# Order of the seven block products in the fused gate/up stage of an fp32 macaron layer

## The chip, the cores and the metric

The kernel runs on one core of one Trainium2 chip. The metric is the device time of one execution in microseconds (us); lower is better. The time before is the median of 3 runs.

## What is computed

One layer of a streaming encoder on 512 frames of width 1024, all in fp32: a half-weighted SwiGLU feed-forward, a mixing stage (a state-space group beside a pooling group), a second half-weighted SwiGLU and a last norm. The change touches the two feed-forwards alone, and of these the gate and up products:

```python
def swiglu(h, w_gate, w_up, w_down):
    return (jax.nn.silu(h @ w_gate) * (h @ w_up)) @ w_down

x = x + 0.5 * swiglu(rms_norm(x, ffn1_norm[i]), ffn1_w_gate[i], ffn1_w_up[i], ffn1_w_down[i])
...
x = x + 0.5 * swiglu(rms_norm(x, ffn2_norm[i]), ffn2_w_gate[i], ffn2_w_up[i], ffn2_w_down[i])
```

The hidden width is 2816, so 22 tiles of 128 columns in each feed-forward.

## The kernel before

Every engine's program is written out by hand, and engines meet on semaphores. An fp32 product is made of three products of fp32r halves: each weight block is split into a high part (ScalarE, ACT, a copy) and a low part (VectorE, DVE, a subtraction), the moving side too, and TensorE (PE) runs high x high, high x low, low x high (lines 1681 to 1683 for the products below, 1616 to 1618 and 1699 to 1701 for others).

**Items.** A feed-forward is a list of items, and PE takes them strictly in order. Some tiles are done directly (4 in the first feed-forward, 2 in the second). The others go two tiles at a time as a *quad*: the gate and up blocks of two tiles, with the inner dimension halved (2 x 512) and the frames halved (2 x 256), are multiplied in seven block products instead of eight, by Winograd's scheme. There are 9 quads in the first feed-forward (2, 4 and 3, in three groups of tiles) and 10 in the second (3, 4 and 3); eight "down" items follow each group. A quad that follows another in its group is called chained; 13 of the 19 are.

**The seven parts.** `A11` and `A12` use weight blocks as they came from memory (raw) and parts of the normed input. `SUM1` to `SUM4` use sums of weight blocks, that DVE makes (`first_sum` to `fourth_sum`, lines 1113, 1123, 1129, 1135); `A22` is raw with combined inputs. `SUM1`, `SUM2`, `SUM3` and `A22` read the combined inputs `thi`/`tlo`, the others the normed input `xfhi`/`xflo`. A part is 24 matmuls of 128x256. The parts' numbers, set in line 87, are the order in which PE runs them.

**Banks and who empties them.** For quad q, `A11`, `SUM2`, `SUM3` and `A22` go to bank q%2 and add to what is there; `SUM1` and `SUM4` go to bank 2, `A12` to bank 3. A running sum that is needed has to be copied out before the next part adds to the same bank. ACT does that in `copy_product` (line 756) three times in a quad: after `A11` (semaphore `p1_read`), after `SUM1` (`p5_read`) and after `SUM2` (`u2_read`). PE's side of it, in `product`:

```python
                bank = PB[{SUM1: 2, SUM4: 2, A12: 3}.get(part, q % 2)]
                opens = part in (A11, SUM1, A12)
...
                if part == SUM2:
                    pe.wait_ge(p1_read, q + 1)
                if part == SUM3:
                    pe.wait_ge(u2_read, q + 1)
                if part == SUM4:
                    pe.wait_ge(p5_read, q + 1)
                if part == A22:
                    pe.wait_ge(c22_done, q + 1)
                pe.wait_ge(w_hi, n + 1)
                pe.wait_ge(w_lo, n + 1)
```

Then DVE adds a bank to each copy (`gather`, line 1142, while PE is at `SUM3`, `SUM4`, `A22`), GpSimd (POOL) scales the gates (line 611), ACT applies SiLU (`silu_even`, `silu_odd`, lines 762 and 768), DVE multiplies (`act_even`, `act21`, `act22`, lines 1154, 1160, 1167; `gate21`, line 1147), and ACT and DVE split the result (`split_act`, line 777; `act_low`, line 1080). What comes after the last product of a quad is done beside the first parts of the next one.

**Order on ACT and DVE.** Each walks the same list of items. In item n, ACT does the copies that are written for this part, then SiLU of the odd tile, then converts the weights of item n+3 (line 708, four buffers, so it waits until PE has finished item n-1), then the rest. DVE does gathers, sums and the low parts of item n+2 (line 1047), then the rest of the quad before.

Of the kernel before, what the change touches and what calls it, by code (L numbers as in the profile page):

```python
# [83 lines left out]


PARTS = 7
A11, SUM1, SUM2, A12, SUM3, SUM4, A22 = range(PARTS)
QUADS = []


# [87 lines left out]
def token_major(f, it):  # L178

    return f == 1 and it.group == 2 and it.d >= DK - LAST  # L180
# [42 lines left out]
def build(nc, t, out):  # L223
    with ExitStack() as ctx:
# [464 lines left out]
        def _(act):  # L689
# [60 lines left out]
            def copy_product(q, part, i, bank, ready, reader):  # L750

                act.wait_ge(unit_done, QUADS[q].base + part + 1)
                if q >= 2:
                    act.wait_ge(reader, q - 1)
                act.wait_ge(t_lo, KH * (QUADS[q].ffn + 1))
                act.activation(post[:, q % 2, i, :], PB[bank][:, :], ACT.Copy).then_inc(ready, 1)

            def silu_even(q):
                act.wait_ge(r11_ready, q + 1)
                act.wait_ge(r12_ready, q + 1)  # L760
                gate = post[:, q % 2, 0:3:2, 0:HALF]
                act.activation(gate, gate, ACT.Silu).then_inc(silu0, 1)

            def silu_odd(q):
                act.wait_ge(r22_ready, q + 1)
                act.wait_ge(r21_ready, q + 1)
                gate = post[:, q % 2, 1:4:2, 0:HALF]
                act.activation(gate, gate, ACT.Silu, scale=-1.0).then_inc(silu1, 1)
# [10 lines left out]
            def ffn(f, last):  # L779

                items, m0 = ITEMS[f], START[f]
                converted = m0 + RING + 2 * (f == 0)
                for r, it in enumerate(items):
                    n = m0 + r
                    before = items[r - 1] if r else None
                    q = it.quad
                    chained = it.kind == "product" and QUADS[q].chained
                    if it.kind == "product" and it.part == SUM1:
                        copy_product(q, A11, 0, q % 2, p1_read, act0_ready)
                    if it.kind == "product" and it.part == SUM2:  # L790
                        copy_product(q, SUM1, 1, 2, p5_read, act22_ready)
                    if it.kind == "product" and it.part == A12:
                        copy_product(q, SUM2, 2, q % 2, u2_read, act0_ready)
                    if chained and it.part == SUM1:
                        silu_odd(q - 1)
                    if before is not None and before.kind == "direct":
                        direct_post(f, before)
                    if converted <= n + 3 < M_FFN2 + len(FFN2):
                        convert(n + 3)
                    if chained and it.part == A11:  # L800
                        silu_even(q - 1)
                    if chained and it.part == SUM2:
                        split_act(q - 1, 0)
                    if chained and it.part == SUM3:
                        split_act(q - 1, 1)
                    if f == 0 and it.kind == "direct" and RING <= it.raw < RING + KH - 1:
                        combination_hi(0, it.raw - RING + 1)
                    if f and it.kind == "direct" and it.raw == 0:
                        combination_hi(1, KH - 1)
                    if it.kind == "down" and it.d == 0:  # L810
                        silu_even(q)
                        silu_odd(q)
                        split_act(q, 0)
                        split_act(q, 1)
                    if it.kind == "down" and it.group == 2 and it.d:
                        last(it.d - 1)
# [141 lines left out]
            for g in range(4):  # L958
                for d in range(2):
                    q, tile = 2 * g + d, U_ORDER[2 * g + d]  # L960
# [69 lines left out]
        def _(dve):  # L1030
# [45 lines left out]
            def act_low(f, tile, e):  # L1076

                dve.wait_ge(act_hi, FT * f + tile + 1)
                local = tile % UB
                dve.tensor_tensor(actlo[:, cols(local)], act32[:, e, :], acthi[:, cols(local)].bitcast(F32),  # L1080
                                  ALU.subtract).then_inc(act_lo, 1)
# [19 lines left out]
            def combine_low(f, j):  # L1101
                dve.wait_ge(t_hi, KH * f + j + 1)
                dve.tensor_tensor(tlo[:, :, j, :], t32[:, j, :, :], thi[:, :, j, :].bitcast(F32),
                                  ALU.subtract).then_inc(t_lo, 1)
# [45 lines left out]
            def act_even(q):  # L1150

                dve.wait_ge(silu0, q + 1)
                both = post[:, q % 2, 0:3:2, :]
                dve.tensor_tensor(act32[:, 0, :].rearrange("p (h s) -> p h s", h=2), both[:, :, 0:HALF],
                                  both[:, :, HALF:S], ALU.mult).then_inc(act0_ready, 1)
# [42 lines left out]
            def ffn(f, last):  # L1198

                items, m0 = ITEMS[f], START[f]  # L1200
                converted = m0 + RING + 2 * (f == 0)
                for r, it in enumerate(items):
                    n = m0 + r
                    before = items[r - 1] if r else None
                    q = it.quad
                    product = it.kind == "product"
                    chained = product and QUADS[q].chained
                    if chained and it.part == A11:
                        gate21(q - 1)
                    if it.kind == "down" and it.d == 0:  # L1210
                        gate21(q)
                    if product and it.part == SUM1:
                        fourth_sum(q)
                    if product and it.part == SUM3:
                        gather(q, A12, 0, 3, p1_read, c11_done)
                    if product and it.part == SUM4:
                        gather(q, SUM3, 1, q % 2, p5_read, c22_done)
                    if product and it.part == A22:
                        gather(q, SUM4, 2, 2, u2_read, c12_done)
                    if before is not None and before.kind == "direct":  # L1220
                        direct_post(f, before, n - 1)
                    if before is not None and before.kind == "down" and not token_major(f, before):
                        update(f, before.group, before.d, last)
                    if starts_quad(n + 3):
                        first_sum(ffn_item(n + 3).quad)
                    if starts_quad(n + 2):
                        second_sum(ffn_item(n + 2).quad)
                    if converted <= n + 2 < M_FFN2 + len(FFN2):
                        convert(n + 2)
                    if before is not None and before.kind == "direct" and before.part:  # L1230
                        act_low(f, before.tile, before.tile % 2)
                    if f == 0 and it.kind == "direct" and it.raw >= RING:
                        j = it.raw - RING
                        if j == 0:
                            combine(0, 2, R_N1)
                        combine_low(0, j)
                        if j == 1:
                            combine(0, 3, R_N1)
                    if f and it.kind == "direct" and it.raw:
                        combine_low(1, it.raw)  # L1240
                    if chained and it.part == SUM1:
                        act_even(q - 1)
                    if chained and it.part == SUM2:
                        act_low(f, QUADS[q - 1].tile, 0)
                        act21(q - 1)
                    if chained and it.part == A12:
                        act22(q - 1)
                    if chained and it.part == SUM4:
                        act_low(f, QUADS[q - 1].tile + 1, 1)
                    if starts_quad(n + 1):  # L1250
                        third_sum(ffn_item(n + 1).quad)
                    if it.kind == "down" and it.d == 0:
                        act_even(q)
                        act21(q)
                        act22(q)
                        act_low(f, QUADS[q].tile, 0)
                        act_low(f, QUADS[q].tile + 1, 1)
# [251 lines left out]
            for g in range(4):  # L1509
                for d in range(2):  # L1510
                    q, tile = 2 * g + d, U_ORDER[2 * g + d]
# [516 lines left out]
```

## Time and profile before

| | us |
|---|---|
| median of 3 runs | 986.85 (986.82 to 986.89) |
| the profiled execution, its time | 986.68 |
| its span, first to last instruction | 985.0 |
| PE busy | 976.0 (99%) |
| DVE busy | 756.1 (77%) |
| ACT busy | 481.0 (49%) |
| POOL busy | 204.0 (21%) |

PE is busy for nearly the whole span, and the profile's chain of work that ended last is PE for 97%. Matmuls are pipelined and their ends are modelled, so a matmul of 276 ns starts some 113 ns after the one before it: time lost on PE is read from the starts of matmuls, not from their lengths. "Idle before" in a row is the time that the engine stood still just ahead of an instruction, and the name behind the arrow is who ended it.

### The profile page before, as it was taken

How to read it: one execution, taken by the hardware profiler on the slowest of the kernel's cores; microseconds unless marked ns; L12 is line 12 of the kernel's file. 1: busy time of each engine (PE TensorE's matmuls, PEld its weight loads, DVE VectorE, ACT ScalarE, POOL GpSimd, SP SyncE). 2: the span in 40 equal slices, each digit the busy share in tenths (PEclk: the TensorE clock that was granted, in tenths of full speed). 3: DMA queues.
4: the chain of work that ended last, by engine and by line, in shares of the span. 5: the costliest groups of instructions: out<-in, count | busy, mean ns of one | idle time of the engine just before them, and what ended most of it. 6: DMA issues, size and time to landing. Idle time of an engine off the chain costs nothing.

```text
span 985.0 us, 15298 instructions
## 1 busy us (share of the span) xinstructions
PE 976.0 (99%) x6074; PEld 863.2 (88%) x6074; DVE 756.1 (77%) x921; ACT 481.0 (49%) x670; POOL 204.0 (21%) x172
## 2 busy tenths in 40 slices
PE   9999999999999999999999999999999999999997
PEld 7799889998999878878788878889988999889986
DVE  5888578985698788765579796798966899568964
ACT  6655225552355556664455753545532565325543
POOL 1003002220032222222064361201210223002321
PEclk9999999999999999999999999999999999999999
DMA  9516314562133343434443132263452335513312
GB/s 267 148 58 163 106 32 112 141 154 87 37 109 92 86 129 87 129 92 125 145 130 108 52 99 86 76 160 86 127 154 63 87 94 156 136 43 87 113 38 87
DMA packets 192270, 105.42 MB, mean 107 GB/s; under 512 B 4052, under 2 KB 189496, under 8 KB 192200
## 3 DMA queue, kind: packets, MB, share of 16 engines
q1 hardware_dynamic: 191528, 103.40, 37.7%
q10 hardware_dynamic: 672, 1.05, 0.3%
q8 instruction: 49, 0.80, 0.3%
q14 instruction: 21, 0.17, 0.1%
HBM read 102.30 MB, written 2.13 MB: 106 GB/s over the span
## 4 chain that ended last, share of the span: by engine, by line
PE 97%; DVE 1%; ACT 1%; issue 1%; DVEq 0%; POOL 0%; POOLq 0%
PE bank L1681 12%; PE bank L1683 12%; PE bank L1682 12%; PE bank L1616 9%; PE bank L1618 9%; PE bank L1617 9%; PE bank L1700 8%; PE bank L1701 8%; PE bank L1699 8%; PE bank L1842 1%; PE bank L1771 1%; PE bank L1849 1%; PE bank L1765 1%; PE bank L1768 1%; PE bank L1829 0%
## 5 line engine op out<-in xcount | busy, mean ns | idle before, releaser
L611 POOL TENSOR_TENSOR post<-post,rstd 128x256 f32<-128x256 f32 x57 | 93.1, 1632 | 516.3 <-DVE post L1142 516.3
L1681 PE MATMUL bank<-thi,w_hi_part 128*128 128x256 f32 x608 | 167.8, 276 | 0.0
L1682 PE MATMUL bank<-tlo,w_hi_part 128*128 128x256 f32 x608 | 167.8, 276 | 0.0
L1683 PE MATMUL bank<-thi,w_lo_part 128*128 128x256 f32 x608 | 167.8, 276 | 0.0
L1052 DVE TENSOR_TENSOR w_lo_part<-w_raw,w_hi_part 128x1024 fp32r<-128x1024 f32 (+1 forms) x102 | 129.8, 1274 | 18.3 <-ACT w_hi_part L699 16.1
L1699 PE MATMUL bank<-acthi,w_hi_part 128*128 128x512 f32 x340 | 132.7, 390 | 0.0
L1701 PE MATMUL bank<-acthi,w_lo_part 128*128 128x512 f32 x340 | 132.3, 389 | 0.0
L1700 PE MATMUL bank<-actlo,w_hi_part 128*128 128x512 f32 x340 | 132.3, 389 | 0.0
L1681 PE MATMUL bank<-xfhi,w_hi_part 128*128 128x256 f32 x418 | 115.6, 277 | 0.0
L1682 PE MATMUL bank<-xflo,w_hi_part 128*128 128x256 f32 x418 | 115.5, 276 | 0.0
L1683 PE MATMUL bank<-xfhi,w_lo_part 128*128 128x256 f32 x418 | 115.4, 276 | 0.0
L708 ACT ACTIVATE w_hi_part<-w_raw 128x1024 fp32r<-128x1024 f32 x76 | 80.3, 1057 | 71.8 <-PE bank L1683 36.8
L1682 PEld LDWEIGHTS bank<-tlo,w_hi_part 128*128 128x128 f32 x608 | 114.1, 188 | 0.0
L1683 PEld LDWEIGHTS bank<-thi,w_lo_part 128*128 128x128 f32 x608 | 114.1, 188 | 0.0
L1681 PEld LDWEIGHTS bank<-thi,w_hi_part 128*128 128x128 f32 x608 | 114.1, 188 | 0.0
L712 ACT ACTIVATE w_hi_part<-w_raw 128x1024 fp32r<-128x1024 f32 (+1 forms) x56 | 55.9, 998 | 105.2 <-PE bank L1701 69.9
L1047 DVE TENSOR_TENSOR w_lo_part<-w_raw,w_hi_part 128x1024 fp32r<-128x1024 f32 x76 | 106.1, 1403 | 0.0
L1183 DVE SCALAR_TENSOR_TENSOR upd<-bank,rstd 128x512 f32<-128x512 f32 x46 | 31.8, 690 | 89.4 <-PE bank L1701 89.4
L1616 PE MATMUL bank<-xmhi,w_hi_part 128*128 128x512 f32 x252 | 98.7, 392 | 0.0
L1618 PE MATMUL bank<-xmhi,w_lo_part 128*128 128x512 f32 x252 | 98.2, 390 | 0.0
L1617 PE MATMUL bank<-xmlo,w_hi_part 128*128 128x512 f32 x252 | 98.1, 389 | 0.0
L708 ACT ACTIVATE w_hi_part<-wsum 128x1024 fp32r<-128x1024 f32 x57 | 60.3, 1058 | 74.5 <-PE bank L1683 39.4
(293 smaller groups left out, 2081.9 us busy)
## 6 DMA issues: line engine op xcount, KB each, us to landing
w_raw<-in_ffn_w_gate SPq DMA_DIRECT2D x42, 512.0 KB, 4.0
w_raw<-in_ffn_w_up SPq DMA_DIRECT2D x42, 512.0 KB, 5.1
w_raw<-in_ffn_w_down SPq DMA_DIRECT2D x32, 512.0 KB, 5.1
w_raw<-in_w_in SPq DMA_DIRECT2D x29, 512.0 KB, 3.8
w_raw<-in_w_out SPq DMA_DIRECT2D x16, 512.0 KB, 4.0
w_raw<-in_ffn_w_down SPq DMA_DIRECT2D x16, 384.0 KB, 4.3
decay<-acs_rows SPq DMA_DIRECT2D x16, 256.0 KB, 4.6
out<-xtok SPq DMA_DIRECT2D x4, 512.0 KB, 2.6
```

The costliest lines, as they stand in the source:

```text
L708: act.activation(split(whi, n), weight(q, it.part), ACT.Copy).then_inc(w_hi, 1)
L1047: dve.tensor_tensor(split(wlo, n), weight(it.quad, it.part), split(whi, n).bitcast(F32), ALU.subtract).then_inc(w_lo, 1)
L1052: dve.tensor_tensor(wlo[:, slot(n), 0:blocks], raw[:, src, 0:blocks], whi[:, slot(n), 0:blocks].bitcast(F32), ALU.subtract).then_inc(w_lo, 1)
L1616: pe.matmul(bank, w, h, start=first and n == 0, stop=False)
L1617: pe.matmul(bank, w, l, start=False, stop=False)
L1618: mm = pe.matmul(bank, wl, h, start=False, stop=last and n == blocks - 1)
L1681: pe.matmul(out, w, hi, start=opens and e == 0 and k == 0, stop=False, skip_group_check=True)
L1682: pe.matmul(out, w, lo, start=False, stop=False, skip_group_check=True)
L1683: mm = pe.matmul(out, wl, hi, start=False, stop=end, skip_group_check=True)
L1699: pe.matmul(bank, whi[:, s, k, :], h, start=first and k == ks[0], stop=False)
L1700: pe.matmul(bank, whi[:, s, k, :], l, start=False, stop=False)
L1701: mm = pe.matmul(bank, wlo[:, s, k, :], h, start=False, stop=last and k == ks[-1])
```

## The change

`A12` moves from the fourth place of a quad to the second. PE's order goes from `A11, SUM1, SUM2, A12, SUM3, SUM4, A22` to `A11, A12, SUM1, SUM2, SUM3, SUM4, A22`. Banks, waits, weight sums and the instructions themselves stay as they are. What ACT and DVE do is hung on other parts:

```diff
 PARTS = 7
-A11, SUM1, SUM2, A12, SUM3, SUM4, A22 = range(PARTS)
+A11, A12, SUM1, SUM2, SUM3, SUM4, A22 = range(PARTS)
 QUADS = []
@@ ScalarE, ffn
-                    if it.kind == "product" and it.part == SUM1:
+                    if it.kind == "product" and it.part == A12:
                         copy_product(q, A11, 0, q % 2, p1_read, act0_ready)
                     if it.kind == "product" and it.part == SUM2:
                         copy_product(q, SUM1, 1, 2, p5_read, act22_ready)
-                    if it.kind == "product" and it.part == A12:
+                    if it.kind == "product" and it.part == SUM3:
                         copy_product(q, SUM2, 2, q % 2, u2_read, act0_ready)
-                    if chained and it.part == SUM1:
+                    if chained and it.part == A12:
                         silu_odd(q - 1)
...
-                    if chained and it.part == SUM2:
+                    if chained and it.part == SUM1:
                         split_act(q - 1, 0)
@@ VectorE, ffn
+                    if chained and it.part == A12:
+                        act_even(q - 1)
                     if chained and it.part == SUM1:
-                        act_even(q - 1)
+                        act_low(f, QUADS[q - 1].tile, 0)
                     if chained and it.part == SUM2:
-                        act_low(f, QUADS[q - 1].tile, 0)
                         act21(q - 1)
-                    if chained and it.part == A12:
                         act22(q - 1)
```

On PE, the first quad of the first feed-forward, from the end of `SUM2` on (`thi`/`tlo` into bank 0), in the program before; a row is a line of the code, what it writes and reads, and in brackets the semaphores that it waits for:

```order
L1681 MATMUL bank0<-thi_60,w_hi_part 128x256
L1682 MATMUL bank0<-tlo_61,w_hi_part 128x256
L1683 MATMUL bank0<-thi_60,w_lo_part 128x256
L1681 MATMUL bank3<-xfhi_49,w_hi_part 128x256 [waits w_lo,w_hi,act_ready]
...
L1683 MATMUL bank3<-xfhi_49,w_lo_part 128x256
L1681 MATMUL bank0<-thi_60,w_hi_part 128x256 [waits w_lo,w_hi,u2_read]
```

The same place in the changed program, from the start of `SUM2` to the start of `SUM3`:

```order
L1681 MATMUL bank0<-thi_60,w_hi_part 128x256 [waits w_lo,w_hi,p1_read]
L1682 MATMUL bank0<-tlo_61,w_hi_part 128x256
...
L1683 MATMUL bank0<-thi_60,w_lo_part 128x256
L1681 MATMUL bank0<-thi_60,w_hi_part 128x256 [waits w_lo,w_hi,u2_read]
```

The 24 matmuls of `A12` into bank 3 stood between `SUM2` and `SUM3`; now the row that waits for `u2_read` follows the last matmul of `SUM2`, and both are on bank 0.

On ACT, a chained quad from its item `A12` (after) or `SUM1` (before) to the conversion for the next quad's `A11`. Before:

```order
L756 ACTIVATE post<-bank 128x512 [waits t_lo,act0_ready,unit_done]
L768 ACTIVATE post<-post 128x2x256 [waits r21_ready,r22_ready]
L708 ACTIVATE w_hi_part<-w_raw 128x1024 [waits sum3_ready,unit_done]
L756 ACTIVATE post<-bank 128x512 [waits t_lo,act22_ready,unit_done]
L708 ACTIVATE w_hi_part<-wsum 128x1024 [waits sum4_ready,unit_done]
L777 ACTIVATE acthi<-act_57 128x512 [waits act0_ready]
L756 ACTIVATE post<-bank 128x512 [waits t_lo,act0_ready,unit_done]
L708 ACTIVATE w_hi_part<-w_raw 128x1024 [waits landed7,landed6,unit_done]
L708 ACTIVATE w_hi_part<-w_raw 128x1024 [waits landed1,landed0,unit_done]
```

After:

```order
L756 ACTIVATE post<-bank 128x512 [waits t_lo,act0_ready,unit_done]
L768 ACTIVATE post<-post 128x2x256 [waits r21_ready,r22_ready]
L708 ACTIVATE w_hi_part<-w_raw 128x1024 [waits sum3_ready,unit_done]
L708 ACTIVATE w_hi_part<-wsum 128x1024 [waits sum4_ready,unit_done]
L777 ACTIVATE acthi<-act_57 128x512 [waits act0_ready]
L756 ACTIVATE post<-bank 128x512 [waits t_lo,act22_ready,unit_done]
L708 ACTIVATE w_hi_part<-w_raw 128x1024 [waits landed7,landed6,unit_done]
L756 ACTIVATE post<-bank 128x512 [waits t_lo,act0_ready,unit_done]
L708 ACTIVATE w_hi_part<-w_raw 128x1024 [waits landed1,landed0,unit_done]
```

The second and third copies out of the banks (line 756) stand one place later against the conversions: the third, of `SUM2`, now behind the conversion for `A22`.

On DVE, a chained quad from `gate21` to the gather of `A12`. Before:

```order
L1147 TENSOR_TENSOR post<-bank,rstd 128x256 [waits unit_done]
L1047 TENSOR_TENSOR w_lo_part<-wsum,w_hi_part 128x1024 [waits w_hi]
L1135 TENSOR_TENSOR wsum<-w_raw,wsum 128x1024 [waits sum2_ready,w_lo]
L1047 TENSOR_TENSOR w_lo_part<-w_raw,w_hi_part 128x1024 [waits w_hi]
L1154 TENSOR_TENSOR act_57<-post 128x512 [waits silu0]
L1047 TENSOR_TENSOR w_lo_part<-w_raw,w_hi_part 128x1024 [waits w_hi]
L1080 TENSOR_TENSOR actlo<-act_57,acthi 128x512 [waits act_hi]
L1160 SCALAR_TENSOR_TENSOR act_57<-bank,post 128x256 [waits silu1]
L1047 TENSOR_TENSOR w_lo_part<-wsum,w_hi_part 128x1024 [waits w_hi]
L1167 SCALAR_TENSOR_TENSOR act_57<-post 128x256
L1142 TENSOR_TENSOR post<-post,bank 128x512 [waits p1_read,unit_done]
```

After:

```order
L1147 TENSOR_TENSOR post<-bank,rstd 128x256 [waits unit_done]
L1047 TENSOR_TENSOR w_lo_part<-wsum,w_hi_part 128x1024 [waits w_hi] x2
L1154 TENSOR_TENSOR act_57<-post 128x512 [waits silu0]
L1135 TENSOR_TENSOR wsum<-w_raw,wsum 128x1024 [waits sum2_ready,w_lo]
L1047 TENSOR_TENSOR w_lo_part<-w_raw,w_hi_part 128x1024 [waits w_hi]
L1080 TENSOR_TENSOR actlo<-act_57,acthi 128x512 [waits act_hi]
L1047 TENSOR_TENSOR w_lo_part<-wsum,w_hi_part 128x1024 [waits w_hi]
L1160 SCALAR_TENSOR_TENSOR act_57<-bank,post 128x256 [waits silu1]
L1167 SCALAR_TENSOR_TENSOR act_57<-post 128x256
L1142 TENSOR_TENSOR post<-post,bank 128x512 [waits p1_read,unit_done]
```

The same instructions in another order: the fourth weight sum (line 1135) goes behind two conversions and `act_even`.

## Rows read from the trace of the kernel before

**Rows 1.** The page: span, busy time by engine, granted clock, chain that ended last.
```profile
span 985.0 us, 15298 instructions
...
PE 976.0 (99%) x6074; PEld 863.2 (88%) x6074; DVE 756.1 (77%) x921; ACT 481.0 (49%) x670; POOL 204.0 (21%) x172
...
PEclk9999999999999999999999999999999999999999
...
PE 97%; DVE 1%; ACT 1%; issue 1%; DVEq 0%; POOL 0%; POOLq 0%
```

**Rows 2.** The page's groups of products (count | busy us, mean ns | idle before).
```profile
L1681 PE MATMUL bank<-thi,w_hi_part 128*128 128x256 f32 x608 | 167.8, 276 | 0.0
...
L1681 PE MATMUL bank<-xfhi,w_hi_part 128*128 128x256 f32 x418 | 115.6, 277 | 0.0
```

**Rows 3.** Timeline from `SUM2`'s end to `SUM3`'s start (start, duration, engine, line).
```profile
688.06 0.28 PE L1683 MATMUL bank<-thi,w_lo_part 128*128 128x256 f32 x1
688.17 0.28 PE L1681 MATMUL bank<-xfhi,w_hi_part 128*128 128x256 f32 x1
...
688.37 0.60 ACT L756 ACTIVATE post<-bank 128x512 f32<-128x512 f32 x1 [0.66 <-PE bank L1683]
...
690.89 0.28 PE L1681 MATMUL bank<-thi,w_hi_part 128*128 128x256 f32 x1
```

**Rows 4.** The copies of line 756: count, duration in ns (least/median/most).
```profile
L756 ACT ACTIVATE post<-bank x57: 598/598/603, 61.1 to 928.1; 128x512 f32<-128x512 f32 x57
```

**Rows 5.** Timeline at the kernel's start, where PE waits for ACT and DVE.
```profile
7.59 0.71 ACT L716 ACTIVATE xfhi<-xT,par 128x512 fp32r<-128x512 f32 x1
...
8.35 0.19 PEld L1765 LDWEIGHTS bank<-xfhi,w_hi_part 128*128 128x128 f32 x1 [0.37 <-ACT xfhi L716]
...
14.30 0.19 PEld L1771 LDWEIGHTS bank<-x0hi,w_lo_part 128*128 128x128 f32 x1 [1.05 <-DVE w_lo_part L1267]
14.30 0.51 PE L1771 MATMUL bank<-x0hi,w_lo_part 128*128 128x512 f32 x1 [0.62 <-DVE w_lo_part L1267]
...
14.65 0.40 PE L1771 MATMUL bank<-xfhi,w_lo_part 128*128 128x512 f32 x1
...
14.88 0.39 PE L1765 MATMUL bank<-x0hi,w_hi_part 128*128 128x512 f32 x1
```

**Rows 6.** Timeline of DVE in one chained quad.
```profile
682.28 0.41 DVE L1147 TENSOR_TENSOR post<-bank,rstd 128x256 f32<-128x256 f32 x1
682.61 1.21 DVE L1047 TENSOR_TENSOR w_lo_part<-wsum,w_hi_part 128x1024 fp32r<-128x1024 f32 x1
683.74 1.21 DVE L1135 TENSOR_TENSOR wsum<-w_raw,wsum 128x1024 f32<-128x1024 f32 x1
...
686.01 0.68 DVE L1154 TENSOR_TENSOR act<-post 128x512 f32<-128x512 f32 x1
...
691.09 0.69 DVE L1142 TENSOR_TENSOR post<-post,bank 128x512 f32<-128x512 f32 x1 [0.85 <-PE bank L1683]
...
692.83 1.77 DVE L1047 TENSOR_TENSOR w_lo_part<-w_raw,w_hi_part 128x1024 fp32r<-128x1024 f32 x1
```

**Rows 7.** Timeline of ACT in the same quad.
```profile
680.17 1.06 ACT L708 ACTIVATE w_hi_part<-w_raw 128x1024 fp32r<-128x1024 f32 x1 [1.66 <-PE bank L1683]
...
687.10 0.62 ACT L777 ACTIVATE acthi<-act 128x512 fp32r<-128x512 f32 x1
```

**Rows 8.** Timeline where the second feed-forward's first quad begins.
```profile
660.89 0.28 PE L1681 MATMUL bank<-x0hi,w_hi_part 128*128 128x256 f32 x1
...
661.09 0.69 DVE L1074 TENSOR_TENSOR act<-bank,gbuf 128x512 f32<-128x512 f32 x1 [0.20 <-PE bank L1618]
```

**Rows 9.** Windows: length, busy us by engine (instructions), granted clock, DMA share, GB/s.
```profile
8.00:10.00 2.00, 1.76 (x5) 0.76 (x5) 2.00 (x4) 1.48 (x4) 0.00 (x0) 1.00 1.14 321
978.00:980.00 2.00, 0.86 (x8) 0.66 (x6) 1.15 (x5) 1.26 (x5) 0.00 (x0) 1.00 0.59 238
983.00:985.00 2.00, 0.00 (x0) 0.00 (x0) 0.00 (x0) 0.00 (x0) 0.00 (x0) 0.50 0.53 215
```

## The prediction

> **What bounds the kernel now.** I read the page first: PE is busy for 976.0 of 985.0 us, the chain that ended last is PE for 97%, and the granted clock is 9 (full) in every slice [rows 1]. Then the groups of the products: the engine stood idle 0.0 us ahead of 608 `thi` matmuls and 0.0 ahead of 418 `xfhi` matmuls [rows 2]. So the part of the kernel that the change touches loses nothing on PE. Then the timeline inside one quad, read by the starts of matmuls: the last one of `SUM2` starts at 688.06, the first of `A12` at 688.17, the first of `SUM3` at 690.89 [rows 3]. The step of 0.11 is the same inside a part and from part to part, and a part takes 2.72 us. Hence two things: earlier operands are worth nothing here, since PE waits for none; and every new wait of PE is added to the end in full, 19 times, once for each quad.
>
> **The change part by part.**
>
> *Work.* No instruction is added or removed on any engine; the order shows the same rows in another sequence. Their busy time is worth zero both ways.
>
> *Weight sums get more room.* `SUM1` and `SUM2` start one part (2.72 us) later than before against their sums. PE stood idle for 0.0 us ahead of them [rows 2], so the gain is 0.
>
> *A12 gets less room.* Its weights are raw, so they wait for no sum, only for memory, and `A11` before it has already waited for the same two loads. Its bank (3) must be free: in a later quad since the quad before, in the first quad of a feed-forward when DVE has read the last direct product. There DVE starts that reading 0.20 us after the quad's first matmul and takes 0.69 [rows 8], so it is done at 0.89 where `A12` starts at 2.72. Cost 0, 1.8 us to spare.
>
> *The copy of SUM2 loses its cover.* This is the term that counts. `SUM2` and `SUM3` add to the same bank, and between them ACT must copy the bank out (line 756, semaphore `u2_read`). Before, PE ran `A12` into another bank meanwhile: the copy starts at 688.37, lasts 0.60, and is over at 688.97, while PE needs the bank at 690.89 [rows 3]: 1.92 us to spare. Now `SUM3` follows directly and PE has to stand still. From the moment at which the next matmul would have started (688.17 in this row):
> - 0.20 us until the copy starts. The last matmul has to drain and its signal has to reach ACT; ACT was idle for 0.66 us before it, so this is latency and not a queue [rows 3].
> - 0.60 us of copy; the least, median and most of 57 copies are 598, 598 and 603 ns [rows 4].
> - 0.05 us from the end of the copy until PE moves. The trace of before shows no PE waiting for line 756, so I take the nearest wait of PE for ACT: line 716 starts at 7.59, lasts 0.71 and ends at 8.30; the weight load that waited for it starts at 8.35 [rows 5].
> - 0.11 us for the weight load that nothing hides. At 14.30 load and matmul are recorded at the same instant, and the next matmul starts 0.35 later (14.65), where the following step is 0.23 (14.88) [rows 5]. The excess of 0.12 at this size is close to one step of the products here (0.11), and I take 0.11.
>
> Sum: 0.20 + 0.60 + 0.05 + 0.11 = 0.96 us for a quad, 19 x 0.96 = 18.2 us. Against the profiled execution 986.68 + 18.2 = 1004.9; that execution is 0.17 below the median, so 1005.1 on the median.
>
> The bounds of the restart: if the load were ready, 0.85 for a quad and 16.2 in all, 1003.0. If the whole load of 0.19 were paid [rows 5], and the two further waits of the part (`w_hi`, `w_lo`) cost 0.05 each because PE now meets them after standing still, 0.20 + 0.60 + 0.05 + 0.10 + 0.19 = 1.14, 21.7 in all, 1008.5. The middle value is nearest to row 14.30, which is a PE restart of just this kind.
>
> The low bound can also be set beside a rule. The row shows that the load starts only when the wait ends. The Trainium skill, "TensorE: Matmul & The Clock Gate", section "Step-by-step: what each phase is for", says that PE pulls weight loads ahead of matmuls that are in flight. By that rule a quad would cost 0.85 and the time would be 1003.0; by the row it is 0.96, and the row decides, since a load behind a wait isn't ahead of it.
>
> *Is ACT free when the copy is due?* With a quad's start as zero, the copy is due at 4 x 2.72 + 0.20 = 11.08. In the chained quad of the trace ACT's first conversion, which waits for the last product of the quad before, starts at 680.17 [rows 7], so the quad starts at 680.0; DVE comes to its first instruction (`gate21`) at 682.28 [rows 6], 2.3 late, because it works off the sums and gathers of the quad before. From there it now runs `gate21` (0.33 to the next start), two conversions (1.13 each), `act_even` (0.61) and the fourth sum (1.14), steps from start to start: 0.33 and 1.13 are read in [rows 6], and the others are their durations 0.68 and 1.21 less the same overlap of 0.07 to 0.08: the sum is ready at 2.3 + 0.33 + 2.26 + 0.61 + 1.14 = 6.6. Then ACT: conversion for `SUM4` 1.06, split 0.62 [rows 7], copy of `SUM1` 0.60, conversion for `A22` 1.06, hence free at 10.0. It has 1.1 us to spare, and in the six quads that are not chained more.
>
> *DVE's new order.* `act_low` now waits for ACT's split, which stands behind the conversion for `SUM4`; it starts at about 8.3 rather than 7.75, and the gather of `A12` comes at about 10.8. Before, that gather waited 0.85 for PE [rows 6]; now `A12` is long done, so the wait in the middle replaces the one at the end. What is queued behind `act_low` is the conversion for `SUM4` (done at 10.1, needed at 11.84 + 2.72 = 14.6). With 0.96 us more in a quad, DVE ends a quad no later than before. Cost 0.
>
> *The down items, the mixing stage and the last stage* keep their order and their waits; nothing to win or lose. Weight loads from memory are issued by SP on the same events as before.
>
> **The rivals.**
>
> *A: ACT comes late to the copy (slower still).* If DVE's fourth sum came over 1.1 us later, ACT's chain would push the copy back and each further us would be paid by PE. Some DVE operations of a quad run at 1.77 instead of 1.21 [rows 6]; I count three in that quad. If all three fell ahead of the fourth sum, it would be 1.68 later, 0.6 over the slack. In the 13 chained quads 13 x 0.6 = 7.8 us more, 1012.9. Against it: the slow ones lie where the gathers are, and those stay behind the fourth sum.
>
> *B: the granted clock falls.* PE would now stand still in each quad. If after each wait one part ran at 1.2 instead of 2.4 GHz, its 2.72 would become 5.44: 19 x 2.72 = 51.7 more, 1056.8. For it: the clock is 0.50 in the last 2 us of the span, after PE's work had ended in the window from 978 [rows 9]. Against it: in the window 8 to 10, where PE waits several times, it is 1.00 [rows 9]. The Trainium skill, "TensorE: Matmul & The Clock Gate", section "A second HAM failure mode: psum-queue depth-cycling", describes a kernel in which frequent short pauses between groups of matmuls made the clock swing; the window from 8 to 10 speaks against that here.
>
> *C: no change.* The copy stays hidden, because PE doesn't have to wait for it: that would need the copy to be over when `SUM3` is due, 0.80 us sooner than the row has it, so a copy that starts before `SUM2` has written its last columns, or another bank. Then the time is 986.9, and less only if products had waited before, which they didn't. Against it: the order puts the wait for `u2_read` right behind `SUM2`, on the same bank. This is also the case in which the change doesn't do what it says. It decides only if the semaphore is up early, and only this copy raises it.
>
> **How the numbers follow.** Forecast 0.91: 1005.1, from 1003.0 to 1008.5. A 0.04 (1012.9), B 0.02 (1056.8), C 0.03 (986.9). The range is the forecast's own, 1003.0 to 1008.5, which leaves less than 2 in 10 outside. About 0.2% (2 us) is what a measurement of this kernel can tell from no change. Slower by more: 0.97, from forecast, A and B. Within it: 0.025, faster: 0.005, together C.
>
> **What would show it.** In the profile after: the chain shows line 756 19 times as the one that releases PE, at 0.60 us each; the matmuls of line 1681 that read `thi` have idle time ahead of them for the first time; the step into `SUM3` is about 1.07 (0.96 + 0.11) from the last matmul of `SUM2`, and every other step stays 0.11. Busy time of DVE and ACT stays at 756 and 481, the granted clock at 9. It would be wrong if the step into `SUM3` were 0.11 (C) or above 1.3 (A), or if matmuls of 276 ns were longer (B).

## The result and the profile after

| | before | changed |
|---|---|---|
| median | 986.84 us (4 runs) | 1005.52 us (1005.31 to 1005.79, 4 runs) |
| span of the profiled execution | 985.0 us | 1003.7 us |

The ratio is 1.0192 with a 95% interval of 1.0179 to 1.0205: the change makes the kernel slower by 18.7 us. 1005.1 was predicted, with a range of 1003.0 to 1008.5.

The page of the changed kernel, the lines that answer to [rows 1] and [rows 2]:

```profile
span 1003.7 us, 15298 instructions
...
PE 981.8 (98%) x6074; PEld 865.5 (86%) x6074; DVE 755.3 (75%) x921; ACT 479.6 (48%) x670; POOL 204.2 (20%) x172
...
PEclk9999999999999999999999999999999999999999
...
PE 95%; ACT 2%; DVE 1%; issue 1%; DVEq 0%; POOL 0%; POOLq 0%
...
L1681 PE MATMUL bank<-thi,w_hi_part 128*128 128x256 f32 x608 | 170.2, 280 | 13.0 <-ACT post L756 13.0
...
L1681 PE MATMUL bank<-xfhi,w_hi_part 128*128 128x256 f32 x418 | 115.8, 277 | 0.0
```

The number of instructions and the clock are the same, and the busy time of ACT and DVE is the same within 1.4 us. What is new is that ACT has 2% instead of 1% of the chain that ended last, and that PE stands idle for 13.0 us ahead of the `thi` matmuls, all ended by line 756, the copy. The list of waits says how often (engine and line <- who ended the wait: us in total, times, longest):

```profile
ACT post L756 <- PE bank L1683: 58.0, 49, 1.7
...
ACT w_hi_part L708 <- DVE wsum L1135: 18.4, 13, 1.7
...
PEld bank L1681 <- ACT post L756: 16.8, 19, 0.9
...
PE bank L1681 <- ACT post L756: 13.0, 19, 0.7
```

There are 19 waits of PE for line 756, one for each of the 19 quads. The idle time of PE is smaller than what is lost, because the modelled end of a matmul reaches into the pause; the loss is read from the starts. This is the place of [rows 3] in the changed kernel, the end of `SUM2` and the start of `SUM3` (start, duration, engine, line):

```profile
700.44 0.19 PEld L1682 LDWEIGHTS bank<-tlo,w_hi_part 128*128 128x128 f32 x1
700.55 0.28 PE L1682 MATMUL bank<-tlo,w_hi_part 128*128 128x256 f32 x1
...
700.67 0.28 PE L1683 MATMUL bank<-thi,w_lo_part 128*128 128x256 f32 x1
...
700.98 0.60 ACT L756 ACTIVATE post<-bank 128x512 f32<-128x512 f32 x1 [1.17 <-PE bank L1683]
...
701.63 0.19 PEld L1681 LDWEIGHTS bank<-thi,w_hi_part 128*128 128x128 f32 x1 [0.88 <-ACT post L756]
701.63 0.39 PE L1681 MATMUL bank<-thi,w_hi_part 128*128 128x256 f32 x1 [0.69 <-ACT post L756]
...
701.85 0.28 PE L1682 MATMUL bank<-tlo,w_hi_part 128*128 128x256 f32 x1
...
701.97 0.28 PE L1683 MATMUL bank<-thi,w_lo_part 128*128 128x256 f32 x1
...
702.09 0.28 PE L1681 MATMUL bank<-thi,w_hi_part 128*128 128x256 f32 x1
```

The step from the last matmul of `SUM2` to the first of `SUM3` is 0.96 instead of 0.11, so the stall is 0.85; the next step is 0.22, 0.11 too long; and four steps of 0.12 follow (0.02 too long in sum) before the steps are 0.113 again. That is 0.98 for a quad, and 19 x 0.98 = 18.6 of the 18.7 us by which the span grew. All 19 steps into `SUM3` lie between 962 and 964 ns.

### The profile page after: what moved, and what is told of

The parts are those of the page before. It is cut to its first block, busy times and chain, and to the rows that moved or that the text cites. A ratio compares the mean times of both kernels' runs of the same rounds, so it can differ in the third digit from the quotient of the medians.

```text
span 1003.7 us, 15298 instructions
## 1 busy us (share of the span) xinstructions
PE 981.8 (98%) x6074; PEld 865.5 (86%) x6074; DVE 755.3 (75%) x921; ACT 479.6 (48%) x670; POOL 204.2 (20%) x172
## 4 chain that ended last, share of the span: by engine, by line
PE 95%; ACT 2%; DVE 1%; issue 1%; DVEq 0%; POOL 0%; POOLq 0%
PE bank L1681 13%; PE bank L1682 12%; PE bank L1683 12%; PE bank L1616 9%; PE bank L1618 9%; PE bank L1617 9%; PE bank L1701 7%; PE bank L1699 7%; PE bank L1700 7%; ACT post L756 1%; PE bank L1842 1%; PE bank L1771 1%; PE bank L1849 1%; PE bank L1765 1%; PE bank L1768 1%
## 5 line engine op out<-in xcount | busy, mean ns | idle before, releaser
L1681 PE MATMUL bank<-thi,w_hi_part 128*128 128x256 f32 x608 | 170.2, 280 | 13.0 <-ACT post L756 13.0
L1683 PE MATMUL bank<-thi,w_lo_part 128*128 128x256 f32 x608 | 168.1, 276 | 0.0
L1681 PEld LDWEIGHTS bank<-thi,w_hi_part 128*128 128x128 f32 x608 | 114.1, 188 | 16.8 <-ACT post L756 16.8
L1681 PE MATMUL bank<-xfhi,w_hi_part 128*128 128x256 f32 x418 | 115.8, 277 | 0.0
L1683 PE MATMUL bank<-xfhi,w_lo_part 128*128 128x256 f32 x418 | 115.5, 276 | 0.0
L1683 PEld LDWEIGHTS bank<-thi,w_lo_part 128*128 128x128 f32 x608 | 114.2, 188 | 0.0
```

The lines of the kernel that those rows point to most:

```text
L1681: pe.matmul(out, w, hi, start=opens and e == 0 and k == 0, stop=False, skip_group_check=True)
L1683: mm = pe.matmul(out, wl, hi, start=False, stop=end, skip_group_check=True)
```

## The experiments

Theory: PE pays for the copy between two neighbours on one bank, at its full length and with nothing else. Rivals: the early raw part or the later sums cost by themselves; the rearranged tail does; the clock, or a fixed price of neighbours whatever the copy takes. All medians stand beside runs of the kernel before on the same chip (986.72 to 986.84). Where an edit adds or takes away lines, the same code has a line number some lines off (L1683 or L1680 for L1681).

**Neighbours without the early raw part.** From the kernel before. The copies of `A11` and `SUM1`, `split_act`, `act_low`, `act21`, `act22` and the fourth sum keep their places in the row of seven; the copy of `SUM2` goes one place on, to `SUM3`, since `SUM2` itself is now fourth.

```diff
-A11, SUM1, SUM2, A12, SUM3, SUM4, A22 = range(PARTS)
+A11, SUM1, A12, SUM2, SUM3, SUM4, A22 = range(PARTS)
```

> The kernel before with one swap: A12 goes one place up, so that the order is A11, SUM1, A12, SUM2, SUM3, SUM4, A22. SUM1 stays second, as before, and no raw part is moved next to A11; only SUM2 and SUM3 become neighbours, with the copy of SUM2 hung on SUM3. Theory (PE waits for the copy between neighbours on one bank): 19 times 0.96 to 0.98 us, 1005.1 to 1005.5 us, and all the step into SUM3. Rival (it is the early place of the raw part, or the later weight sums, that costs): about 986.8 us.

Measured: 1005.28 us, ratio 1.0191 (1.0174 to 1.0208). The waits are those of the changed kernel to the digit:

```profile
PEld bank L1681 <- ACT post L756: 16.8, 19, 0.9
PE bank L1681 <- ACT post L756: 13.0, 19, 0.7
```

`SUM1` and the fourth sum stand where they always stood, and no raw part is beside `A11`; that `SUM2` and `SUM3` are neighbours is enough for the whole loss.

**The early raw parts with the cover put back.** From the changed kernel. `fourth_sum`, `act_low` and the split keep the third place, now `SUM2`, and `act21` and `act22` the fourth, now `SUM1`; the copy of `SUM2` goes to `SUM1`, one place up, and that of `SUM1` to `SUM3`, one place on; PE's wait for the combined inputs goes to `SUM2`.

```diff
-A11, A12, SUM1, SUM2, SUM3, SUM4, A22 = range(PARTS)
+A11, A12, SUM2, SUM1, SUM3, SUM4, A22 = range(PARTS)
```

> The changed kernel with SUM1 and SUM2 exchanged: A11, A12, SUM2, SUM1, SUM3, SUM4, A22. Both raw parts still come first, but SUM1, on another bank, stands between SUM2 and SUM3, and the copies of SUM2 and SUM1 move with them. Theory: the copy is hidden again, 986.8 us plus or minus 1, no step into SUM3 longer than 0.12 us. Rival (raw parts first costs by itself): about 1005.5 us. Should the sums now come late for SUM2, PE would wait at SUM2, for the low parts of its weights.

Measured: 986.71 us, ratio 0.9998 (0.9988 to 1.0007). The timeline around the copy of `SUM2` (start, duration, engine, line), and from the page the group of the `thi` matmuls:

```profile
688.05 0.28 PE L1681 MATMUL bank<-thi,w_hi_part 128*128 128x256 f32 x1
...
688.25 0.60 ACT L756 ACTIVATE post<-bank 128x512 f32<-128x512 f32 x1 [0.71 <-PE bank L1683]
...
690.66 0.28 PE L1683 MATMUL bank<-thi,w_lo_part 128*128 128x256 f32 x1
690.77 0.28 PE L1681 MATMUL bank<-thi,w_hi_part 128*128 128x256 f32 x1
...
L1681 PE MATMUL bank<-thi,w_hi_part 128*128 128x256 f32 x608 | 167.8, 276 | 0.0
```

The copy lasts from 688.25 to 688.85 beside `SUM1`, and `SUM3` starts at 690.77 in step. Putting the raw parts first costs nothing and, as the 0.0 of [rows 2] had it, wins nothing either.

**Only the tail put back.** Of the work that follows a quad's products, `act21` alone had gone to a later place in the row; here it goes back.

```diff
                     if chained and it.part == SUM1:
                         act_low(f, QUADS[q - 1].tile, 0)
+                        act21(q - 1)
                     if chained and it.part == SUM2:
-                        act21(q - 1)
                         act22(q - 1)
```

> The changed kernel with the rearranged work behind the products undone: VectorE's act21 goes back from the fourth place of a quad (item SUM2) to the third (item SUM1). Theory (only the stall ahead of SUM3 costs): 1005.5 us plus or minus 0.7. Rival (the rearranged tail delays VectorE or ScalarE and shares in the loss): 1003 us or less.

Measured: 1005.90 us, ratio 1.0196 (1.0179 to 1.0213): the interval holds the 1.0192 of the change. The rearranged tail is neither cause nor cure. The later place of the fourth sum isn't undone here, but in the kernel of 1005.28 us above it has its old place and the loss is there in full.

**The copy made shorter and longer.** Four kernels change what ACT does between `SUM2` and `SUM3`, nothing else. Half of the columns, with the other half of the buffer filled before the wait for the end of `SUM2`:

```diff
-                act.wait_ge(unit_done, QUADS[q].base + part + 1)
...
-                act.activation(post[:, q % 2, i, :], PB[bank][:, :], ACT.Copy).then_inc(ready, 1)
+                cut = slice(0, S)
+                if part == SUM2:
+                    act.activation(post[:, q % 2, i, HALF:S], rstd[:, HALF:S], ACT.Copy)
+                    cut = slice(0, HALF)
+                act.wait_ge(unit_done, QUADS[q].base + part + 1)
+                act.activation(post[:, q % 2, i, cut], PB[bank][:, cut], ACT.Copy).then_inc(ready, 1)
```

> The changed kernel, but ScalarE copies only the first 256 of the 512 columns of SUM2's bank (the other half of the buffer is filled ahead of time from rstd, so the running sum of the second half is left out of the output). ScalarE's 1024 columns take 1.06 us and its 512 columns 0.60 to 0.62, so 256 should take about 0.40. Theory: each stall is 0.20 shorter, 19 times 0.20 = 3.8, 1001.7 us; between 999.8 (if the copy halves to 0.30) and 1005.5. Rival (the stall is a fixed cost of neighbours on one bank, whatever the copy takes): 1005.5 us.

128 columns more, ahead of the copy (two copies and three copies have a whole extra copy in this place, once and twice):

```diff
+                if part == SUM2:
+                    act.activation(gbuf[:, q % 2, 0:P], PB[bank][:, 0:P], ACT.Copy)
                 act.activation(post[:, q % 2, i, :], PB[bank][:, :], ACT.Copy).then_inc(ready, 1)
```

> The changed kernel with a copy of 128 of the bank's 512 columns put ahead of the copy of SUM2. By the durations of 512 and 1024 columns the small copy takes about 0.3 us and the next starts 0.2 to 0.25 later, so the stall is 1.05 to 1.1 long, between those of the changed kernel (0.85) and of two copies (1.34). If the pace of the products after it stays at 113.5 ns: 1005.5 + 19 times 0.22 = 1009.7 us. If a pause of this length already leads to 118 ns: 1015.4 us.

> The changed kernel, in which ScalarE copies SUM2's bank twice, first into a buffer that nobody reads there, and only the second copy raises the semaphore. Two copies in a row start 0.49 to 0.50 us apart in the traces. Theory: each stall grows by 0.50, 19 times 0.50 = 9.5, so 1015.0 us. Rival (the time comes from the clock, from matmul order or from another engine, and the copy only stands beside it): 1005.5 us.

> The changed kernel with SUM2's bank copied three times, only the last copy raising the semaphore. With two copies the stall grew by 0.49 as expected, but the time by 0.76 for each quad, since the 72 products after the stall then ran at 118 instead of 113.5 ns (0.3 us for a quad) at a granted clock of 1.00. Three copies make the stall 0.49 longer again. If the slow pace follows from a long pause: 1019.9 + 19 times 0.49 = 1029.2 us. If it is a matter of the phase in which the products restart, it can be the fast pace again: 1029.2 - 19 times 0.3 = 1023.5 us.

Measured; the step is that from `SUM2`'s last matmul to `SUM3`'s first (113 ns where nothing waits), and the last column counts the quads in which the products after it went on at steps of 118 ns instead of 113.3:

| between SUM2 and SUM3 | step, ns | median, us | ratio (95% interval) | quads at 118 ns |
|---|---|---|---|---|
| half a copy | 749 | 1002.04 | 1.0156 (1.0139 to 1.0173) | 2 of 19 |
| one copy (the change) | 963 | 1005.52 | 1.0192 (1.0179 to 1.0205) | 0 |
| 128 columns and a copy | 1130 | 1014.18 | 1.0278 (1.0261 to 1.0295) | 19 |
| two copies | 1450 | 1019.91 | 1.0334 (1.0317 to 1.0351) | 19 |
| three copies | 1940 | 1030.13 | 1.0440 (1.0423 to 1.0458) | 19 |

The waits of PE's weight loads for the copy, in the order of the table (total us, times, longest), half a copy, 128 columns more, two, three:

```profile
PEld bank L1685 <- ACT post L760: 12.7, 19, 0.7
```
```profile
PEld bank L1683 <- ACT post L758: 20.0, 19, 1.1
```
```profile
PEld bank L1683 <- ACT post L758: 26.0, 19, 1.4
```
```profile
PEld bank L1684 <- ACT post L759: 35.4, 19, 1.9
```

The duration of the copies of line 756 (760 there) in the kernel with half a copy, least, median and most:

```profile
L760 ACT ACTIVATE post<-bank x57: 383/598/602, 61.4 to 945.4; 128x512 f32<-128x512 f32 x38, 128x256 f32<-128x256 f32 x19
```

The stall follows the copy, so neither the clock nor a fixed price explains it: 214 ns less for half a copy (it takes 383 ns instead of 598), and 487 and 490 more for each further copy. With the signal and the release as they are, half a copy gives 0.20 + 0.38 + 0.05 = 0.63, and the step has 0.749 - 0.113 = 0.64. But the times of the three longer ones do not follow from the stall alone. Two copies were expected at 1015.0 and took 1019.9, a miss of 4.9 us. The timeline after the stall with two copies shows where they are:

```profile
710.03 0.39 PE L1683 MATMUL bank<-thi,w_hi_part 128*128 128x256 f32 x1 [1.17 <-ACT post L758]
...
710.26 0.28 PE L1684 MATMUL bank<-tlo,w_hi_part 128*128 128x256 f32 x1
...
710.49 0.28 PE L1683 MATMUL bank<-thi,w_hi_part 128*128 128x256 f32 x1
...
710.61 0.28 PE L1684 MATMUL bank<-tlo,w_hi_part 128*128 128x256 f32 x1
...
710.73 0.28 PE L1685 MATMUL bank<-thi,w_lo_part 128*128 128x256 f32 x1
710.85 0.28 PE L1683 MATMUL bank<-thi,w_hi_part 128*128 128x256 f32 x1
710.96 0.28 PE L1684 MATMUL bank<-tlo,w_hi_part 128*128 128x256 f32 x1
```

and the window of its `SUM3` and `SUM4` (length, busy us by engine with instructions, granted clock, DMA share, GB/s):

```profile
710.03:715.79 5.76, 5.76 (x48) 5.76 (x49) 3.77 (x4) 2.48 (x3) 1.72 (x2) 1.00 1.02 277
```

The steps stay at 0.12, 118 ns in the mean, through the 72 matmuls of `SUM3`, `SUM4` and `A22`, and return to 113 within the first ten matmuls of the next quad: 72 x 4.45 ns = 0.32 us for a quad. The same two parts in the changed kernel take 2.85 + 2.72 = 5.57 us instead of 5.76. With that term the sums close: for two copies 19 x (1.34 + 0.11 + 0.32) = 33.6 against 33.1 measured, for 128 columns more 19 x (1.02 + 0.11 + 0.32) = 27.6 against 27.5, for three 19 x (1.83 + 0.11 + 0.32) = 42.9 against 43.4, and for half a copy 19 x (0.64 + 0.13) + 2 x 0.3 = 15.2 against 15.3. The 0.5 us that three copies leave over stand in the 13 chained quads, where the slower steps go on some 12 matmuls longer, into `A11` of the next quad: 13 x 0.04 us. The expectation of three copies had named the slower pace with 1029.2 (measured 1030.13), that of 128 columns with 1015.4 (measured 1014.18).

**Another reader.** From the changed kernel; the copy of `SUM2` goes to `SUM4`, the gathers, the second split and the second `act_low` move with the parts, and `fourth_sum` goes one place up, to `A12`, since `SUM4` is now needed earlier.

```diff
-A11, A12, SUM1, SUM2, SUM3, SUM4, A22 = range(PARTS)
+A11, A12, SUM1, SUM2, SUM4, SUM3, A22 = range(PARTS)
```

> The changed kernel with SUM3 and SUM4 exchanged: A11, A12, SUM1, SUM2, SUM4, SUM3, A22. SUM4 (bank 2) now covers the copy of SUM2, but SUM3 and A22, on one bank, become neighbours, and between them it is VectorE that has to read the bank (the gather, 0.68 us, instead of the copy, 0.60). Theory: the step into SUM3 is free, the one into A22 costs 0.20 + 0.68 + 0.05 + 0.13 = 1.06 us if VectorE is free by then, 19 times that 20.1, so 1007.0 us; each us that VectorE comes late is paid on top. Rival (only SUM2's place counts): about 986.8 us.

Measured: 1008.15 us, ratio 1.0216 (1.0199 to 1.0233). The copy of `SUM2` is hidden, and PE now waits for DVE's gather between `SUM3` and `A22`; DVE was free, and its row holds two gathers of which the first releases PE:

```profile
811.59 0.28 PE L1682 MATMUL bank<-thi,w_lo_part 128*128 128x256 f32 x1
...
811.90 1.28 DVE L1142 TENSOR_TENSOR post<-post,bank 128x512 f32<-128x512 f32 x2 [0.48 <-PE bank L1682]
...
812.64 0.19 PEld L1680 LDWEIGHTS bank<-thi,w_hi_part 128*128 128x128 f32 x1 [0.98 <-DVE post L1142]
```

The step is 1.06 us in every quad, so the stall is 0.94 = 0.20 + 0.69 + 0.05, against 0.85 with ACT. Expected were 1007.0. Of the other 1.1 us some 0.8 are again the pace: in 11 of 19 quads the 24 matmuls of `A22` went on at 118 ns, and these quads take 0.07 us longer than the other eight. The rest is the 0.02 of slower steps behind each restart, 0.4 in all. So it takes no particular reader: ACT's copy and DVE's addition both stop PE for as long as they read the bank between two neighbours.

None of the kernels tried is faster than the one before, and the 0.0 us of idle PE ahead of these products in [rows 2] had left them nothing to win.

## Why the prediction held, and what it missed

**What bounds the kernel.** "Every new wait of PE is added to the end in full, 19 times" held: 18.6 of the 18.7 us stand in the steps at `SUM3`. That earlier operands are worth nothing is shown by the covered order: 986.71.

**The copy.** Of the four terms three are in the rows of after as they were summed: 0.20 from the due start (700.67 + 0.11 = 700.78) to 700.98, 0.60 of copy, 0.05 from its end (701.58) to the weight load (701.63). The fourth, 0.11 for the load that nothing hides, is the step of 0.22. Its size was carried over from a restart with 512 columns, where the excess was 0.12; that it fits 256 columns too was a guess that came out. Its place I had wrong: the step into `SUM3` was forecast at 1.07 and every other at 0.11, and the step into `SUM3` is 0.96, with the 0.11 in the step behind it, as in the row at 14.30 [rows 5], where the longer step also follows the restart. Mis-sized was the end of the restart: after the load I had the full pace at once, and four slower steps, 0.02 for a quad, 0.4 us in all, were left out. They are the difference between 1005.1 and 1005.5.

**Luck.** The prediction has no term for a slower pace behind a stall, and the runs show one. In the change all 19 quads were back at 113 ns within the first eight matmuls. In the run with the tail put back, at the same stall, one quad went on at 118 ns and took 0.29 us longer. With that in all 19 quads the change would have come to 1005.5 + 5.5 = 1011.0 by my estimate, outside the range.

**The bounds.** The upper one had 0.10 for the two further waits of the part, and these cost nothing that can be seen: release and first matmul lie 0.05 apart with three waits as with one. The lower one went by a weight load that is ready in time. The load in the row starts at 701.63, together with its matmul and not ahead of the wait. The Trainium skill, "TensorE: Matmul & The Clock Gate", section "Step-by-step: what each phase is for", has weight loads pulled ahead of matmuls in flight; the trace agrees with that where matmuls follow each other without a wait (the load for the matmul at 700.55 starts at 700.44), while behind the wait the load comes with its matmul, at 701.63.

**ACT's and DVE's order.** Predicted was ACT free 1.1 us before the copy is due; it stood idle for 1.17 [the copy's row above]. The order that I had worked out shows in the trace of the same quad (first DVE's rows, then two conversions on ACT, of which the second waits for the fourth sum):

```profile
691.46 0.41 DVE L1147 TENSOR_TENSOR post<-bank,rstd 128x256 f32<-128x256 f32 x1
...
694.67 1.21 DVE L1135 TENSOR_TENSOR wsum<-w_raw,wsum 128x1024 f32<-128x1024 f32 x1
...
697.58 0.69 DVE L1080 TENSOR_TENSOR actlo<-act,acthi 128x512 fp32r<-128x512 f32 x1 [0.57 <-ACT acthi L777]
...
700.00 0.68 DVE L1142 TENSOR_TENSOR post<-post,bank 128x512 f32<-128x512 f32 x1
```

```profile
690.06 1.06 ACT L708 ACTIVATE w_hi_part<-wsum 128x1024 fp32r<-128x1024 f32 x1 [1.66 <-PE bank L1683]
...
695.97 1.06 ACT L708 ACTIVATE w_hi_part<-wsum 128x1024 fp32r<-128x1024 f32 x1 [1.08 <-DVE wsum L1135]
```

The new wait of `act_low` for the split is there (0.57), and ACT waits for the fourth sum in the 13 chained quads. One size was off without a price: with the quad's start at 689.9, DVE comes to `gate21` 1.6 us late, not 2.3 as before. The gather of `A12` at 700.00 has no idle time before it, so DVE no longer loses the 0.85 us that it waited there before [rows 6]; that this is why it comes sooner to `gate21` was not tested.

**The rivals.** A (ACT late) fell with the 1.17 us of idle time, and with 19 steps that are alike within 2 ns. B (the clock) fell: the granted clock is full in every slice, and 1.00 in the window of two copies above, behind a pause of 1.34. The Trainium skill, "TensorE: Matmul & The Clock Gate", section "A second HAM failure mode: psum-queue depth-cycling", tells of short pauses that make the clock swing; with 19 pauses of up to 1.83 us no run here shows that. C (hidden) fell with the 19 waits of PE for line 756.

## What to carry to other kernels

When parts of a chain add to one accumulator bank and a partial sum has to be read out between them, the part in between does not stand there by chance: it is the cover of that read. Before moving it, list for each bank who reads it between two writers, and keep a part on another bank there; here `SUM1` served as well as `A12`. Where PE has no idle time, giving its operands more room is worth nothing, and the price of a lost cover can be summed from rows: signal, read, release, and one weight load. The sum is a lower bound where the products behind the stall can run on at a slower pace, as below.

## What the runs showed that I had not expected

After a stall the products ran at one of two paces, at a granted clock of 1.00: about 113.3 ns for a 128x256 step, or 117.8. The pace of 118 ns stayed until the down items or the first matmuls of the next quad (with three copies some 12 longer), and cost up to 0.32 us for a quad, a third of a stall of 1.02. The length of the pause does not settle it: 0.64 us led to the slower pace in 2 of 19 quads, 0.85 in none (the change) and 1 (the tail put back), 0.94 in 11 (behind DVE), and 1.02 to 1.83 in all. Where both paces occur in one kernel, they differ from the first step behind the restart on: 222 to 223 ns in the quads with 113, 225 to 226 in those with 118. With three copies, though, 221 to 222 went with 118. What sets the pace was not tested and stays open; the moment at which PE starts again is one candidate.
